# A fused encoder layer on eight cores: the two heads of the tail queries in one matmul, and the first segment's output projection ordered by token tile with its norm in two groups

### What is the reference?

```python
D_MODEL, BATCH, SEQ, HEAD_DIM, N_HEADS_A, N_HEADS_B, D_FF, CONV_W = 1024, 4, 8192, 64, 8, 8, 2816, 3

def forgetting_attention(q, k, v, f_logit):          # q, k, v: (B, S, 8, 64)
    c = cumsum(log_sigmoid(f_logit), axis=1)
    s = q @ k^T / 8 + c[t] - c[s], masked to s <= t
    return softmax(s) @ v

def conv_ffn(h, w_up, w_conv, b_conv, w_down):
    a = h @ w_up                                     # 1024 -> 5632
    a = causal_depthwise_conv_width_3(a) + b_conv
    g, val = split(a, 2)
    return (silu(g) * val) @ w_down                  # 2816 -> 1024

def reference(x, ...):
    h = rms_norm(x, norm_mix_g)
    z = h @ w_in                                     # u_a, v_a, q, k, v, f
    out_a = spatial_gating(gelu(u_a), gelu(v_a), ...)
    out_b = forgetting_attention(q, k, v, f + f_bias)
    x = x + concat(out_a, out_b) @ w_out
    x = x + conv_ffn(rms_norm(x, norm_ffn_g), w_up, w_conv, b_conv, w_down)
    return rms_norm(x, norm_final_g)
```

### What does the change do?

- Tails: the queries `QH` are stored for both heads of a pair side by side with zeros in the other head's 64 rows, so that one matmul on 128 rows gives the scores of both heads (32 columns), and one matmul with 130 columns of values gives both heads' sums (of which the diagonal blocks are used). 60 + 60 matmuls of a unit become 30 + 30. ScalarE copies the diagonal blocks out at the end.
- The buffers of the tails' K and V go from 4 to 6, with the loads of K and V spread over other steps.
- First segment: `WH` stands first, and `WO` goes tile by tile, both column halves of a tile in turn. The norm is taken in two groups: tiles 0 and 1 with the tails, while tiles 2 and 3 are still to be finished, then tiles 2 and 3. The gap of 18 becomes one of 2 ahead of tiles 0, 1 and the tails and one of 14 ahead of tiles 2 and 3.
- `V_AHEAD` 7 to 6, `WGE_AHEAD` 10 to 9, `WGD_AHEAD` 13 to 14; the load of a V chunk is issued two steps earlier.

```diff
-H_LOAD = {5: 4, 9: 5, 13: 6, 17: 7}
+H_LOAD = {1: (4, 1), 3: (5, 0), 5: (5, 1), 7: (6, 0), 9: (6, 1), 11: (7, 0), 13: (7, 1)}
+GAP_A, GAP_B = 2, 14
@@ Plan
-        for n in range(2):
-            c += [(("WO", 0, n, t), 8) for t in range(4)] + [(("WH", 0, n, 0), 8)]
-        gap[len(c)] = 18
-        c += [(("T", 0, t, 0), 2.2 + REST) for t in range(4)] + [(("TH", 0, 0, 0), 1)]
+        c += [(("WH", 0, n, 0), 8) for n in range(2)]
+        for t in range(4):
+            c += [(("WO", 0, n, t), 8) for n in range(2)]
+        gap[len(c)] = GAP_A
+        c += [(("T", 0, t, 0), 2.2 + REST) for t in range(2)] + [(("TH", 0, 0, 0), 1)]
+        gap[len(c)] = GAP_B
+        c += [(("T", 0, t, 0), 2.2 + REST) for t in range(2, 4)]
@@
-    NBH, NHU, NKU = 60, 8, 4
+    NBH, NHU, NKU = 60, 8, 6
-    V_AHEAD, WGE_AHEAD, WGD_AHEAD = 7, 10, 13
+    V_AHEAD, WGE_AHEAD, WGD_AHEAD = 6, 9, 14
-        QH = T("QH", [128, 4, NT], BF16)
+        QH = T("QH", [128, 4, 2, NT], BF16)
@@ SyncE: first loads, and the ring of K and V chunks
-                elif z < 4:
-                    load_x(0, z - 2)
-                for i in range(8 if z == 4 else 0):
+                elif z > 2:
+                    load_x(0, z - 3)
+                if z == 2:
+                    sp.wait_ge(s_hpv, 6)
+                for i in range(8 if z == 2 else 0):
                     sp.dma_start(out=X[1][2 * i:2 * i + 2, 3, :], ...)
-                    if s == st.chunks[n][0] + 3:
-                        if n + NKR < len(st.chunks):
-                            load_k(n + NKR)
-                        if n + NVR < len(st.chunks):
-                            load_v(n + NVR)
+                    if s == st.chunks[n][0] + 1 and n + NVR < len(st.chunks):
+                        load_v(n + NVR)
+                    if s == st.chunks[n][0] + 3 and n + NKR < len(st.chunks):
+                        load_k(n + NKR)
@@ VectorE: the first segment's norm
+            def first_rs(g):
+                v.wait_ge(s_sqn, 2 * g + 2)
+                if g == 0:
+                    v.wait_ge(s_sqh, 1)
+                lo, hi = (7, 10) if g == 0 else (10, 12)
+                x = ST[:, lo:hi]
+                step(v.tensor_scalar(out=x, in0=x, scalar1=EPS * D, scalar2=None, op0=ALU.add))
+                rsqrt(x, ST[:, lo + 49:hi + 49], ST[:, 49:49 + hi - lo])
+                norm_back(0, 2 * g)
+                norm_back(0, 2 * g + 1)
+                if g == 0:
+                    v.scalar_tensor_tensor(out=HBH[0:NT, :], in0=XH, scalar=ST[0:NT, 56:57], in1=G2[0:NT, :],
+                                           op0=ALU.mult, op1=ALU.mult).then_inc(s_hbh, 1)
@@
                     add_x(c, X[i % 2][:, y, x * 512:(x + 1) * 512])
+                    if i == 0 and x == 1 and y == 2:
+                        first_rs(0)
@@ TensorE: a tail unit's scores and values
-                for e in range(2):
-                    pe.matmul(bank(6 + e)[:, 0:HB2 * NT], lhsT=ident[:], rhs=MASKH[:, k0 * NT:(k0 + HB2) * NT],
+                z = HB2 // 2
+                for g in range(2):
+                    m = MASKH[:, (k0 + g * z) * NT:(k0 + (g + 1) * z) * NT].rearrange("p (b t) -> p b t", t=NT)
+                    pe.matmul(bank(6 + g)[:, 0:2 * z * NT], lhsT=ident[:], rhs=m.unsqueeze(2).to_broadcast([128, z, 2, NT]),
                               start=True, stop=False, skip_group_check=True)
                 for kb in range(HB2):
-                    for e in range(2):
-                        kr = slice(64 * e, 64 * e + 64)
-                        r = pe.matmul(bank(6 + e)[:, kb * NT:(kb + 1) * NT], lhsT=KU[b][kr, kb * 128:(kb + 1) * 128], rhs=QH[kr, hp, :],
-                                      start=False, stop=True, skip_group_check=True)
+                    r = pe.matmul(bank(6 + kb // z)[:, kb % z * 2 * NT:(kb % z + 1) * 2 * NT], lhsT=KU[b][:, kb * 128:(kb + 1) * 128],
+                                  rhs=QH[:, hp, :, :].rearrange("p e t -> p (e t)"), start=False, stop=True, skip_group_check=True)
@@
-                for e in range(2):
-                    for kb in range(HB2):
-                        r = pe.matmul(bank(4 + e)[:, 260:325], lhsT=PH[u % 2][:, e, kb * NT:kb * NT + 128],
-                                      rhs=VU[b][:, kb * VW + 65 * e:kb * VW + 65 * e + 65], start=False,
-                                      stop=half == 1 and kb == HB2 - 1, skip_group_check=True)
+                for kb in range(HB2):
+                    r = pe.matmul(bank(4)[:, 260:390], lhsT=PH[u % 2][:, kb * 2 * NT:kb * 2 * NT + 128],
+                                  rhs=VU[b][:, kb * VW:(kb + 1) * VW], start=False, stop=half == 1 and kb == HB2 - 1, skip_group_check=True)
```

### What did one profiled run look like?

How to read it: one execution, slowest core, us unless ns; L and a number is a source line. 1 busy time by engine, 2 the same in 40 slices (tenths; PEclk the granted TensorE clock), 3 DMA queues, 4 the chain that set the end, 5 groups by cost and what they waited for, 6 DMA issues and landing times.

```text
span 2496.5 us, 65830 instructions; the slowest of 8 cores (2481.3 to 2496.5 us)
## 1 busy us (share of the span) xinstructions
PE 2295.9 (92%) x21518; PEld 1119.6 (45%) x21518; DVE 1883.9 (75%) x3481; ACT 1805.8 (72%) x2417; POOL 269.3 (11%) x386
## 2 busy tenths in 40 slices
PE   5899999987799999989998999899999999998997
PEld 2444444445454444434444444444444444444443
DVE  5777777764589868876887688778867886788696
ACT  4566666634688878877887888788878877876461
POOL 2000000000001011101110011011101110211241
PEclk9999999998899999999999999999999999999998
DMA  9989998767445323442444334334333443343221
GB/s 273 260 212 261 273 271 271 235 202 243 150 150 162 128 88 120 134 147 85 125 127 147 107 122 135 123 121 130 120 115 119 139 131 106 116 137 115 89 94 68
DMA packets 236552, 383.84 MB, mean 154 GB/s; under 512 B 19120, under 2 KB 181424, under 8 KB 234176
## 3 DMA queue, kind: packets, MB, share of 16 engines
q1 hardware_dynamic: 235936, 379.04, 49.3%
q10 hardware_dynamic: 288, 0.59, 0.1%
HBM read 318.09 MB, written 61.47 MB: 152 GB/s over the span
## 4 chain that ended last, share of the span: by engine, by line
PE 63%; DVE 16%; issue 12%; ACT 5%; SPq 1%; DMA 1%; DVEq 1%; ACTq 0%; POOL 0%; POOLq 0%
PE PS L1771 19%; PE PS L1683 11%; PE PS L1781 10%; PE PS L1661 10%; PE PS L1506 4%; PE PS L1728 4%; ACT PT L952 3%; PE PS L1511 2%; DVE Y L1288 1%; DVE Y L1310 1%; DVE ACTT L1297 1%; DVE VP L1223 1%; PE PS L1491 1%; PE PS L1636 1%; DVE LNS L1065 1%
## 5 line engine op out<-in xcount | busy, mean ns | idle before, releaser
L952 ACT ACTIVATE PT<-PS 128x1024 bf16<-128x1024 f32 (+3 forms) x1152 | 1078.6, 988 | 276.9 <-PE PS L1661 231.6
L1771 PE MATMUL PS<-HT,WR 128*128 128x512 bf16 x2816 | 732.3, 384 | 20.5 <-ACT AG L925 8.4
L1683 PEld LDWEIGHTS PS<-VP,PT 128*128 128x128 bf16 x8832 | 383.0, 99 | 349.4 <-issue 220.1
L1683 PE MATMUL PS<-VP,PT 128*128 128x65 bf16 x8832 | 469.6, 196 | 17.4 <-DVE OB L1245 10.8
L1457 POOL COPY AG<-AHALO 128x2 f32<-128x2 f32 x352 | 219.1, 635 | 2064.2 <-PE PS L1771 1117.9
L1223 DVE TENSOR_TENSOR VP<-VR,WG 128x1040 bf16<-128x1040 bf16 x288 | 356.1, 1237 | 100.9 <-PE PS L1683 100.5
L1661 PE MATMUL PS<-QR,KR 64*128 64x512 bf16 (+2 forms) x2304 | 363.1, 380 | 41.1 <-ACT PT L952 39.2
L1771 PEld LDWEIGHTS PS<-HT,WR 128*128 128x128 bf16 x2816 | 233.9, 98 | 210.2 <-issue 39.3
L1781 PE MATMUL PS<-WD,ACTT 128*128 128x512 bf16 x1232 | 320.5, 382 | 0.0
L1506 PE MATMUL PS<-WIN,HTA 128*128 128x512 bf16 (+1 forms) x1600 | 272.0, 323 | 5.5 <-DVE SQ L1143 5.2
L1324 DVE SCALAR_TENSOR_TENSOR Y<-AG,WC,Y 128x512 f32<-128x512 f32 x332 | 257.3, 780 | 0.0
(11 more groups left out here) (197 smaller groups left out, 1974.8 us busy)
## 6 DMA issues: line engine op xcount, KB each, us to landing
WR<-wusc SPq DMA_DIRECT2D x176, 512.0 KB, 3.9
VR<-vsc SPq DMA_DIRECT2D x288, 130.0 KB, 3.4
KR<-ksc SPq DMA_DIRECT2D x288, 128.0 KB, 3.3
XA<-x SPq DMA_DIRECT2D x15, 2048.0 KB, 12.4
WST<-w_up SPq DMA_DIRECT2D x44, 512.0 KB, 9.4
WR<-wosc SPq DMA_DIRECT2D x16, 1024.0 KB, 5.4
X<-x SPq DMA_DIRECT2D x16, 1024.0 KB, 7.1
out<-X SPq DMA_DIRECT2D x32, 512.0 KB, 3.0
```

What stands on the lines that cost most here:

```text
L952: a.activation(out=PT[s % NPT][:, :, d * 128:512], in_=sc[:, :, d * 128:512], func=AF.Exp).then_inc(s_exp, 1)
L1683: r = pe.matmul(PSUM[:, o:o + 65], lhsT=PT[s % NPT][:, e, q * 128:(q + 1) * 128], rhs=VP2[n % NPR][:, q // 2, (kb % 4) * VW + 65 * e:(kb % ...
L1771: r = pe.matmul(b, lhsT=WR[:, q % 4, k * 256 + y * 128:k * 256 + (y + 1) * 128], rhs=HT[:, k, :], start=(k == 0), stop=(k == 7))
```

### What were the times without the change?

| | before |
|---|---|
| time, median of 3 runs | 2494.59 us (2493.16 to 2495.66) |
| the profiled execution: its time | 2498.04 us |
| its span on the slowest core (core 4) | 2496.5 us |
| spans of the 8 cores | 2481.3 to 2496.5 us |
| busy: TensorE / VectorE / ScalarE / GpSimd | 92% / 75% / 72% / 11% |
| chain of waits, shares: PE / DVE / issue / ACT | 63% / 16% / 12% / 5% |
| mean granted TensorE clock of core 4 | 0.964 |

### What did the forecast say?

TensorE was taken to set the pace by its own work and gaps. Savings of 5 + 3 + 4 = 12 us, taken as 11 because loads moved together may stall, gave 2484 us, range 2474 to 2493 in 8 of 10 cases.

### Faster or slower?

New time over old: 0.9896, so faster.

The changed kernel takes 2467.48 us (median of 4, 2465.28 to 2470.46) where the kernel before, beside it, took 2493.88 us: a ratio of 0.9896 with a 95% interval of 0.9879 to 0.9913, or 26.4 us. The forecast was 2484 us with a range of 2474 to 2493: the direction was right, the gain is more than twice the one forecast. In some executions the cores of one die show a lower granted clock and take longer; every time here is the median of the executions without that.

The account below looks back on a forecast made before the run.

Parts of the forecast that it names:

- the tails at 5 + 3 us: Tails' stretch: half as many value matmuls, 14 us for 19.5, save 5 us; fewer instructions save about 3 us idle.
- The idle term: TensorE's issue idle ahead of the tails' and neighbouring value matmuls, 4.6 and 6.1 us: fewer instructions save about 3 us.
- The scores at 0 to 1 us: Tails' score matmuls, 7.6 us: 240 on 128 rows take about the same as before, 0 to 1 us saved.
- The norm at 4 us: First norm: most of the transposes' 9 us wait goes, part comes back as other waits or VectorE work; 4 us saved.
- Its second step: First segment's list: the gap total falls from 18 to 16 matmuls' pace, counted as nothing.
- The way to the other side: Earlier V loads, later V scaling: 0.05 us lost on each of 288 attention chunks costs 14 us, about 2498 us; slower 0.08.

### Why the forecast had the direction and missed the size

**Main cause.** The tails' two heads by one matmul gave 15.4 us of the 26.4: with the two matmuls for each block put back and all else as changed, the kernel took 2482.88 us in place of 2467.48, and the stretch of the tails 67.2 us in place of 52.6. It does so by halving the number of instructions, not by shortening the array's work. At the full clock a unit's 60 score matmuls took 0.91 us and the 30 merged ones 0.91 us, 60 value matmuls 2.00 us and 30 merged ones 1.91 us: 0.7 us for all eight units. What the old form paid for was the supply of instructions. Its short matmuls started 86 in 2 us, the instruction queue brought 11 packets of 16 KB in 69 us, and several came late: TensorE stood still in the middle of a series for 1.3 to 3.1 us on core 4. That the stops were waits for instructions is shown: on core 4 they stood 256 or 512 instructions from each other, and each ended 1.3 to 1.4 us after a packet of instructions had ended.

After four of the six stops of core 4 the clock fell to its lower level, 1.2 GHz. About 27 us of the stretch were granted at half (0.80 of 68.6 us), 24 of them behind stops, and a series of 60 values behind one took 3.46 us in place of 2.00. In the changed kernel 5.6 us were at half (0.95 of 51.6 us), all of them at the stretch's start.

Cutting most of the later K and V loads from the kernel before, with every matmul left in place (it leaves out the right result of the tails), shortened the same stretch from 69.1 to 58.2 us and the kernel to 2482.2 us from 2493.9: a second, independent way to the same stops. With the changed kernel's tail loads put back into 4 buffers and bursts it took 2468.97 us: with half the instructions the bursts hardly hurt, 1.5 to 3 us. That a packet comes late because it queues behind the bulk packets is what both runs fit; the packet's own waiting time is not in the profile, so this last link is argued.

**The step that failed: the tails at 5 + 3 us.** The forecast priced the tails at 8 us: the 480 value matmuls at 19.5 us and their 240 merged ones at 14, 5 us saved, and 3 us of issue idle. Measured were 16.5 us in the tails' stretch. The merged values took 15.3 us, so the group's fall of 4.2 us came out near, but for another reason. At the full clock the old ones take 16.0 us (8 units at 2.00) and the merged ones 15.3; the other 3.5 us of the 19.5 were work at the lower clock, nearly all of it behind stops, and went with them. The term was missing that all work in the stretch, attention's own too, is priced by the clock: attention's 208 value matmuls fell from 11.7 to 10.1 us. In total busy time fell by 9.3 us on core 4 and idle time by 7.7 us, where the forecast had 5 to 6 and 3. The idle term was mis-sized too: 4.6 and 6.1 us of "issue", together 10.7, were taken as a cost that goes down in part with the instructions. Over all cores the issue idle went from 12.2 to 3.2 us, by three quarters, while the matmuls and weight loads of the stretch fell by a little over a third (2629 to 1671 on core 4). A supply that falls behind only now and then no longer does so, for the most part, once less is asked of it.

**The scores at 0 to 1 us.** Right: 7.6 us before, 7.7 after. The forecast took 16 ns a matmul as a sign that two heads already ran side by side; that the 60 old ones took the same 0.91 us as the 30 merged ones fits this.

**The norm at 4 us.** The forecast took 4 us off the transposes' wait for the norm, and that local part held: 9 us of waits of the transposes became 3.4 on core 4, and the stretch of projection and norm went from 63.8 to 59.2 us. Its second step, that a gap of 16 in place of 18 is nothing, did not hold for the steady stage. With the gap at 18 and everything else as changed the kernel took 2469.97 us, 2.5 us more, and the steady stage 1421.5 us in place of 1415.8 on the median core; core by core it is 2 to 6 us, and 10 on one core, and on the four cores looked at 2 to 5 us more are waits of TensorE for buffers that ScalarE and VectorE empty. It rests on one profiled execution of each and two times of the kernel, so its size is uncertain, and that a shift of the list of linear chunks against the attention steps is the mechanism is argued. With order, norm and gap all put back it took 2480.45 us, 13.0 us more than the changed kernel: 9 us on the median core, of which 4.0 lie in projection and norm and 2.6 in the steady stage, and the other 4 us on the slowest core only, which stays open. The four parts taken back one at a time add up to 15.4 + 1.5 + 13.0 - 2.0 = 27.9 us, 26.4 within their intervals of about 4 us each.

**The way to the other side.** The forecast feared that V scaled a step later would stall 288 attention chunks and cost 14 us. It did not: 26.4 us were gained with it in. Taking the settings of V's timing back gave 2465.49 us, 2 us less, which the intervals do not tell from nothing, and the 67 us of VectorE waits that the setting removed (102.0 to 35.2 us) were worth nothing.

### What carries over to other kernels?

Where a series of short matmuls shows "issue" idle in places in which the program waits for nothing, and the DMA share is near 1, count instructions, not columns: here one matmul that does the work of two was worth 15.4 us of kernel time where its array time said 0.7. Whether such stops are waits for instructions can be tested in a trace: count the instructions between them, and look for a packet of the instruction queue just ahead of each end. Before a row's busy time is carried into a sum, look at the granted clock of its stretch, and ask whether the change removes what pulled the clock down. And a list that is paced against another by an even rate has a phase: a small shift at its start is to be measured, not taken as zero (2 to 6 us of a 1416 us stage went with one here).

### What of the hardware was not expected

TensorE's instruction supply limited it inside straight-line code. In the kernel before 11 packets of 16 KB came in 69 us, and late ones stopped it six times (median of the cores) for 12.2 us in all; in the changed kernel 7 packets came in 52 us and the stops took 3.2 us, even though the DMA share of that shorter stretch is higher (0.93 against 0.72 on core 4). The stops stood at multiples of 256 instructions from each other, and TensorE went on 1.1 to 1.6 us after a packet had ended. The packets themselves took 0.9 to 1.2 us on core 4, those of a stop no longer than the others, so what differs is when they came.

Not every stop lowered the clock. On core 4 those of 3.1, 2.0, 1.5 (at 595 us) and 2.6 us were followed by 6.8, 3.4, 6.8 and 6.8 us at half clock, those of 1.5 (at 603 us) and 1.35 us by none. The tails' stretch became 16.5 us shorter where the issue idle fell by 9.0 us, so a stop cost more than its own length.
